# Hybrid decoder trunk with eight experts: the gather of the next tokens and the gate take other places in the queues of ScalarE and VectorE

## The chip, the core and the metric

The kernel runs on one core of one Trainium2 chip. The metric is the device time of one execution, in microseconds (us). Its engines are TensorE (matmuls), VectorE, ScalarE, GpSimd and SyncE; each works through a queue of its own, in order, and they meet only at semaphores. Weights come from HBM by DMA, which SyncE issues.

## The reference

Two layers work on 264 tokens (a prompt of 256, and 8 samples) of width 1024. Each has a mixer (a gated linear recurrence and a second recurrent unit side by side) and a feed-forward part: dense in layer 0, eight experts in layer 1. The change touches only the experts (per expert w1 and w3 are 1024 x 3584, w2 is 3584 x 1024; TOP_K is 2):

```python
def swiglu(h, w1, w3, w2):
    return (jax.nn.silu(h @ w1) * (h @ w3)) @ w2

def moe_ffn(h, router_w, w1, w3, w2):
    t = h.reshape(B * L, D)
    logits = (t @ router_w).astype(f32)
    top_v, top_i = lax.top_k(logits, TOP_K)
    probs = jax.nn.softmax(top_v, axis=-1)
    gates = jnp.sum(jax.nn.one_hot(top_i, N_EXPERTS, dtype=f32) * probs[..., None], axis=1)
    out = jnp.zeros((B * L, D), f32)
    for e in range(N_EXPERTS):
        y = swiglu(t, w1[e], w3[e], w2[e]).astype(f32)
        out = out + gates[:, e:e + 1] * y
    return out.astype(h.dtype).reshape(B, L, D)
```

## The kernel before

All matmuls of weights work in three passes. Each fp32 operand is split into a high part, rounded to the matmul's type, and a low part, what is left; `mm3` (L1368) multiplies high by high, high by low, and low by high.

**Units.** Weights arrive in units of 1 MB, [128 x 2048] each. SyncE loads a unit into one of six buffers `raw`. ScalarE copies it into one of three buffers `w_hi` (`hi`, L499 to L507). VectorE subtracts and writes one of three buffers `w_lo` (`lo`, L791 to L796). TensorE uses both in twelve matmuls. The semaphores of this chain are `landed` (DMA), `hi_made` (ScalarE), `split` (VectorE; it also frees the raw buffer for unit u+6) and `used` (TensorE; it frees `w_hi` and `w_lo` for unit u+3).

**Steps.** An expert takes seven steps, each over 512 of the 3584 hidden columns. A step works through six units, called 4 to 9 after `EX_BASE + 4` to `EX_BASE + 9`: 4 and 5 are w1 of the next step, 6 and 7 its w3, 8 and 9 are w2 of this step. In TensorE's queue (`step`, L1705) a step is: units 4 and 5 (`up_half`), four transposes of the gated activations (`turn`, L1679), units 6 and 7, then units 8 and 9 (`down_half`). ScalarE makes the high parts, the silu (L719) and the high part of the transposed activations `gT` (L723). VectorE makes the low parts, the product with the silu (`gate`, L1270) and the low part of `gT` (L1279). The first units, 0 to 3, stand ahead of the first step.

**Experts.** The tokens of an expert are gathered into 128 slots. Their rows come by an indirect DMA into `xg_tok`. In the last step but one of an expert (`turns` is set) TensorE turns them in eight transposes (`turn_slots`, L1653) behind unit 7 and ahead of unit 8, and raises `xg_turned` behind the last. ScalarE then makes the high part of `xg` in two halves (`gather_high`, L706) and VectorE the low part (`gather_low`, L1255). TensorE waits for both before it goes on to the last step, which begins the next expert's units. In the first step of an expert VectorE also copies the sums of the expert before it out of PSUM (`y_out`, L1263); the copies wait until its last two units are used.

**Order.** Each engine's queue is written out by hand, with loops over experts and over steps. A wait holds back all that stands behind it on its engine. `gate(s, w3_used)` waits until `used` has reached `w3_used`; a larger constant in it means a later unit.

Of the kernel before, what the change touches and what calls it, by code (L numbers as in the profile page):

```python
# [34 lines left out]
D_FF, D_FFE, EXPERTS = 2816, 3584, 8  # L35
# [14 lines left out]
RAW, SPLIT = 6, 3  # L50
# [7 lines left out]
EX_STEPS = D_FFE // 512  # L58
# [6 lines left out]
FF_USED = 2 * FF_STEPS  # L65
# [14 lines left out]
def trunk(nc, x_prompt, x_sample, state_hgrn, state_lru, state_conv, norm1_g, w_in, lower_bounds,  # L80
# [5 lines left out]
    with ctx:  # L86
# [172 lines left out]
        def unit_of(base, i=0):  # L259

            return base % RAW, base % SPLIT, 16 * (base // RAW + 1) + 16 * i, base + RAW * i
# [225 lines left out]
        def _(act):  # L487
# [11 lines left out]
            def hi(base, i=0, done=None):  # L499

                r, s, lands, u = unit_of(base, i)
                act.wait_ge(landed[r], lands)
                if done is not None:
                    act.wait_ge(*done)
                elif u >= SPLIT:
                    act.wait_ge(*freed(u - SPLIT))
                act.activation(w_hi[:, s, :], raw[:, r, :], ACT.Copy).then_inc(hi_made, 1)  # L507
# [165 lines left out]
            with act.Fori(0, (FF_STEPS - 1) // 2) as i:  # L673
                for k in range(2):
                    s = i * 2 + (k + 1)
                    b = FF_BASE + 2 + 3 * k
# [29 lines left out]
            def gather_high(it, half):  # L706

                act.wait_ge(xg_turned, START + it + 1)
                act.activation(xg[:, 0, 4 * half:4 * half + 4, :],  # L709
                               ps[:, 5 + half, :].rearrange("p (c n) -> p c n", c=4),  # L710
                               ACT.Copy).then_inc(xg_hi, 1)

            def unit(j, i):
                hi(EX_BASE + j, i, (used, i * RAW + (FF_USED + j - SPLIT + 1)))

            def silu(s, w1_used):
                act.wait_ge(used, w1_used)
                act.wait_ge(g_done, START + s)
                act.activation(ex_silu[:, :], ps[:, 0, :], ACT.Silu).then_inc(silu_done, 1)  # L719

            def turned_high(s):
                act.wait_ge(g_turned, START + s + 1)
                act.activation(gT[:, 0, :, :].rearrange("p j n -> p (j n)"), ps[:, 2, :],  # L723
                               ACT.Copy).then_inc(gT_hi, 1)

            def step(i, turns=None):


                for j in range(4):
                    unit(4 + j, i)  # L730
                turned_high(i)
                silu(i + 1, i * RAW + (FF_USED + 6))
                unit(8, i)
                unit(9, i)
                if turns is not None:
                    gather_high(turns, 0)
                    gather_high(turns, 1)

            def expert(b, e):
                i = b * BLOCK_STEPS + e * EX_STEPS  # L740
                with act.Fori(1, EX_STEPS - 1) as s:
                    step(i + (s - 1))
                step(i + (EX_STEPS - 2), b * EXPERTS + e + 1)

            def expert_block(b):
                i = b * BLOCK_STEPS
                if isinstance(b, int):
                    gather_high(0, 0)
                    gather_high(0, 1)
                for j in range(3 if isinstance(b, int) else 0, 4):  # L750
                    unit(j, i)
                silu(i, i * RAW + (FF_USED + 2))
                with act.Fori(0, EXPERTS - 1) as e:
                    expert(b, e)
                    step(i + e * EX_STEPS + (EX_STEPS - 1))
                expert(b, EXPERTS - 1)
                unit(4, i + (BLOCK_STEPS - 1))
                unit(5, i + (BLOCK_STEPS - 1))
                turned_high(i + (BLOCK_STEPS - 1))
# [23 lines left out]
        def _(dve):  # L783
# [7 lines left out]
            def lo(base, i=0):  # L791

                r, s, _, u = unit_of(base, i)
                dve.wait_ge(hi_made, u + 1)
                dve.tensor_tensor(w_lo[:, s, :], raw[:, r, :], w_hi[:, s, :].bitcast(F32),  # L795
                                  ALU.subtract).then_inc(split, 1)  # L796
# [402 lines left out]
            def make_pick(it, column):  # L1199

                dve.wait_ge(slots_done, START + it)
                for t in range(3):
                    dve.tensor_scalar(pick[:, t, :], iota[:, :],
                                      place[:, t, bass.ds(column, 1)], None, ALU.is_equal
                                      ).then_inc(pick_ready, 1)
# [49 lines left out]
            def gather_low(it, half):  # L1255

                dve.wait_ge(xg_hi, it * 2 + (half + 1))
                dve.tensor_tensor(xg[:, 1, 4 * half:4 * half + 4, :],
                                  ps[:, 5 + half, :].rearrange("p (c n) -> p c n", c=4),
                                  xg[:, 0, 4 * half:4 * half + 4, :].bitcast(F32), ALU.subtract  # L1260
                                  ).then_inc(xg_lo, 1)

            def y_out(it, i, half, ahead=4):  # L1263

                dve.wait_ge(used, i * RAW + (FF_USED + ahead))
                dve.wait_ge(y_free, START + it)
                dve.tensor_copy(y_f[:, 512 * half:512 * half + 512], ps[:, 3 + half, :]
                                ).then_inc(y_ready, 1)

            def gate(s, w3_used):  # L1270
                dve.wait_ge(used, w3_used)
                dve.wait_ge(silu_done, s + 1)
                dve.wait_ge(g_turned, START + s)
                dve.tensor_tensor(ex_g[:, :], ex_silu[:, :], ps[:, 1, :], ALU.mult
                                  ).then_inc(g_done, 1)

            def turned_low(s):
                dve.wait_ge(gT_hi, s + 1)
                dve.tensor_tensor(gT[:, 1, :, :].rearrange("p j n -> p (j n)"), ps[:, 2, :],  # L1279
                                  gT[:, 0, :, :].rearrange("p j n -> p (j n)").bitcast(F32),  # L1280
                                  ALU.subtract).then_inc(gT_split, 1)

            def step(i, w3_used, it=None, e=None, turns=None):

                lo(EX_BASE + 4, i)
                lo(EX_BASE + 5, i)
                gate(i, w3_used)
                if it is not None:
                    y_out(it, i, 0)
                lo(EX_BASE + 6, i)  # L1290
                if it is not None:
                    y_out(it, i, 1)
                lo(EX_BASE + 7, i)
                turned_low(i)
                lo(EX_BASE + 8, i)
                if it is not None:
                    make_pick(it + 1, e + 1)
                lo(EX_BASE + 9, i)
                if turns is not None:
                    gather_low(turns, 0)  # L1300
                    gather_low(turns, 1)

            def expert(b, e, w3_used):
                it, i = b * EXPERTS + e, b * BLOCK_STEPS + e * EX_STEPS
                step(i, w3_used, it, e)
                for s in range(1, 3):
                    step(i + s, (i + s) * RAW + (FF_USED + 2))
                slot_tokens(it + 1)
                with dve.Fori(4, EX_STEPS - 1) as s:
                    step(i + (s - 1), (i + (s - 1)) * RAW + (FF_USED + 2))  # L1310
                n = i + (EX_STEPS - 2)
                step(n, n * RAW + (FF_USED + 2), turns=it + 1)

            def expert_block(b):
                i = b * BLOCK_STEPS
                if isinstance(b, int):
                    gather_low(0, 0)
                    gather_low(0, 1)
                for j in range(3 if isinstance(b, int) else 0, 4):
                    lo(EX_BASE + j, i)  # L1320
                expert(b, 0, i * RAW + (FF_USED + 4))
                with dve.Fori(1, EXPERTS) as e:
                    n = i + (e * EX_STEPS - 1)
                    step(n, n * RAW + (FF_USED + 2))
                    expert(b, e, (n + 1) * RAW + (FF_USED + 2))
                n = i + (BLOCK_STEPS - 1)
                lo(EX_BASE + 4, n)
                gate(n, n * RAW + (FF_USED + 2))
                lo(EX_BASE + 5, n)
                turned_low(n)  # L1330
                dve.wait_ge(pick_ready, (b * EXPERTS + EXPERTS) * 3 + 3)
                dve.tensor_scalar(place[:, :, :], place[:, :, :], -float(SLOTS), None, ALU.add
                                  ).then_inc(pos_moved, 1)
                dve.wait_ge(pos_moved, b + 1)
# [449 lines left out]
```

## Time and profile before

| | us |
|---|---|
| Median of 3 runs | 1577.41 (1575.99 to 1580.04) |
| The profiled execution's own time | 1575.99 |
| Its span, first to last instruction | 1574.2 |
| TensorE busy with matmuls in the span | 1504.9 |
| VectorE, ScalarE busy | 1255.5, 959.3 |

Times in rows are microseconds from the start of the span, unless marked ns. PE is TensorE's matmuls, PEld its weight loads (they overlap the matmuls), DVE is VectorE, ACT ScalarE, SPq the DMA queue of SyncE. A row of the view of instructions in order of time has: start, length, engine, line, operation, output and inputs with their shapes, how many instructions are merged in it, and in brackets how long the engine stood idle before it and what released it. A matmul's length is modelled and overlaps the next one's; the distance of starts is its pace. A row of the view by windows has: the stretch, its length, the busy time of each engine with the number of its instructions, the granted clock of TensorE (1.00 is 2.4 GHz, 0.50 is 1.2 GHz), the share of the DMA engines' time, and GB/s. A row of the view of waits has: who waited for whom, us in total, times, the longest.

### The profile page before, as it was taken

How to read it: one execution, taken by the hardware profiler on the slowest of the kernel's cores; microseconds unless marked ns; L12 is line 12 of the kernel's file. 1: busy time of each engine (PE TensorE's matmuls, PEld its weight loads, DVE VectorE, ACT ScalarE, POOL GpSimd, SP SyncE). 2: the span in 40 equal slices, each digit the busy share in tenths (PEclk: the TensorE clock that was granted, in tenths of full speed). 3: DMA queues.
4: the chain of work that ended last, by engine and by line, in shares of the span. 5: the costliest groups of instructions: out<-in, count | busy, mean ns of one | idle time of the engine just before them, and what ended most of it. 6: DMA issues, size and time to landing. Idle time of an engine off the chain costs nothing.

```text
span 1574.2 us, 23155 instructions
## 1 busy us (share of the span) xinstructions
PE 1504.9 (96%) x8402; PEld 1301.9 (83%) x8402; DVE 1255.5 (80%) x1228; ACT 959.3 (61%) x803; POOL 63.8 (4%) x63
## 2 busy tenths in 40 slices
PE   6999899998999899999999999999999999999992
PEld 4999899998999778888888888888888888888871
DVE  5887766666687768888888888888888889888884
ACT  4446443435446366777777777777776777677771
POOL 3000100000000100000000000000000000000000
PEclk9999999999998799999999999999999999999996
DMA  9541655544441559999999999999999999999972
GB/s 295 181 135 54 221 198 178 185 160 152 148 135 48 196 188 370 384 348 382 374 361 380 373 353 382 373 357 374 373 362 377 365 367 370 370 366 369 374 267 97
DMA packets 215265, 446.34 MB, mean 284 GB/s; under 512 B 7464, under 2 KB 63200, under 8 KB 214952
## 3 DMA queue, kind: packets, MB, share of 16 engines
q1 hardware_dynamic: 208176, 421.59, 75.0%
q0 software_dynamic: 5904, 21.74, 3.7%
q10 hardware_dynamic: 1136, 2.36, 0.4%
q8 instruction: 31, 0.51, 0.1%
q14 instruction: 18, 0.15, 0.0%
HBM read 433.98 MB, written 11.75 MB: 283 GB/s over the span
## 4 chain that ended last, share of the span: by engine, by line
PE 93%; DVE 4%; DMA 1%; issue 1%; ACT 1%; SPq 0%; DVEq 0%; POOLq 0%
PE ps L1370 28%; PE ps L1372 27%; PE ps L1371 27%; PE ps L1420 2%; PE ps L1683 2%; PE ps L1500 1%; PE ps L1386 1%; PE ps L1520 1%; DVE w_lo L795 1%; PE ps L1614 1%; PE ps L1656 1%; DVE x_tok L1351 0%; PE ps L1509 0%; DVE rstd L813 0%; PE ps L1439 0%
## 5 line engine op out<-in xcount | busy, mean ns | idle before, releaser
L795 DVE TENSOR_TENSOR w_lo<-raw,w_hi 128x2048 fp32r<-128x2048 f32 x401 | 911.6, 2289 | 184.2 <-ACT w_hi L507 177.4
L507 ACT ACTIVATE w_hi<-raw 128x2048 fp32r<-128x2048 f32 x401 | 763.4, 1919 | 242.8 <-PE ps L1372 241.5
L1370 PE MATMUL ps<-w_hi,xg 128*128 128x512 f32 x896 | 359.7, 401 | 2.1 <-ACT xg L709 2.1
L1372 PE MATMUL ps<-w_hi,xg 128*128 128x512 f32 x896 | 355.1, 396 | 0.0
L1371 PE MATMUL ps<-w_lo,xg 128*128 128x512 f32 x896 | 354.8, 396 | 0.0
L1370 PE MATMUL ps<-h_hi,w_hi 128*128 128x264 f32 x736 | 215.8, 293 | 17.3 <-DVE h_lo L822 15.1
L1372 PE MATMUL ps<-h_hi,w_lo 128*128 128x264 f32 x736 | 211.5, 287 | 0.0
L1371 PE MATMUL ps<-h_lo,w_hi 128*128 128x264 f32 x736 | 211.4, 287 | 0.0
L1370 PEld LDWEIGHTS ps<-w_hi,xg 128*128 128x128 f32 x896 | 168.8, 188 | 41.2 <-ACT xg L709 2.3
L1372 PEld LDWEIGHTS ps<-w_hi,xg 128*128 128x128 f32 x896 | 168.7, 188 | 40.8
L1371 PEld LDWEIGHTS ps<-w_lo,xg 128*128 128x128 f32 x896 | 169.0, 189 | 38.0
L1370 PE MATMUL ps<-w_hi,gT 128*128 128x512 f32 x448 | 179.1, 400 | 2.1 <-DVE gT L1279 2.1
L1372 PE MATMUL ps<-w_hi,gT 128*128 128x512 f32 x448 | 177.8, 397 | 0.0
L1371 PE MATMUL ps<-w_lo,gT 128*128 128x512 f32 x448 | 177.7, 397 | 0.0
L1370 PEld LDWEIGHTS ps<-h_hi,w_hi 128*128 128x128 f32 x736 | 141.2, 192 | 19.5 <-issue 16.0
L1371 PEld LDWEIGHTS ps<-h_lo,w_hi 128*128 128x128 f32 x736 | 141.9, 193 | 0.3
L1372 PEld LDWEIGHTS ps<-h_hi,w_lo 128*128 128x128 f32 x736 | 141.2, 192 | 0.0
L1370 PEld LDWEIGHTS ps<-w_hi,gT 128*128 128x128 f32 x448 | 84.6, 189 | 26.6 <-DVE w_lo L795 3.2
L1372 PEld LDWEIGHTS ps<-w_hi,gT 128*128 128x128 f32 x448 | 84.5, 189 | 20.3
L1371 PEld LDWEIGHTS ps<-w_lo,gT 128*128 128x128 f32 x448 | 84.7, 189 | 17.5
L723 ACT ACTIVATE gT<-ps 128x512 fp32r<-128x512 f32 x56 | 33.7, 601 | 74.3 <-PE ps L1683 74.3
L1370 PE MATMUL ps<-ff_hi,w_hi 128*128 128x264 f32 x176 | 50.6, 287 | 0.1
(267 smaller groups left out, 1376.9 us busy)
## 6 DMA issues: line engine op xcount, KB each, us to landing
raw<-in_moe_w_dram SPq DMA_DIRECT2D x336, 1024.0 KB, 7.3
raw<-in_ffn_w_dram SPq DMA_DIRECT2D x33, 1024.0 KB, 5.5
raw<-in_w_in_dram SPq DMA_DIRECT2D x24, 1024.0 KB, 5.9
raw<-in_w_out_dram SPq DMA_DIRECT2D x8, 1024.0 KB, 5.3
hstate<-in_state_hgrn_dram POOLq DMA_DIRECT2D x2, 2048.0 KB, 11.8
out_dram<-hstate POOLq DMA_DIRECT2D x2, 2048.0 KB, 9.2
y_pair<-y_rows POOLq DMA_DIRECT2D x2, 1024.0 KB, 6.3
x_rows<-in_x_prompt_dram SPq DMA_DIRECT2D x1, 1024.0 KB
```

The source lines that it names most:

```text
L507: act.activation(w_hi[:, s, :], raw[:, r, :], ACT.Copy).then_inc(hi_made, 1)
L723: act.activation(gT[:, 0, :, :].rearrange("p j n -> p (j n)"), ps[:, 2, :], ACT.Copy).then_inc(gT_hi, 1)
L795: dve.tensor_tensor(w_lo[:, s, :], raw[:, r, :], w_hi[:, s, :].bitcast(F32), ALU.subtract).then_inc(split, 1)
L1370: pe.matmul(out, l_hi, r_hi, start=start, stop=False)
L1371: pe.matmul(out, l_hi, r_lo, start=False, stop=False)
L1372: return pe.matmul(out, l_lo, r_hi, start=False, stop=stop)
L1386: ins = pe.matmul(ps[:, NORM_BANK[n], 0:T], ones[:, :], sq[:, c, :], start=(c == 0), stop=(c == DC - 1))
L1420: ins = pe.matmul(ps[0:P - half, bank, P * h + half:P * h + P], key[:, h, s:s + P - half], right[:, h, t + half:t + P], start=True, stop=True)
L1500: ins = pe.matmul(ps[:, h, col:col + 1], hstate[:, HEADS * b + h, :], qd[:, h, col:col + 1], start=True, stop=True)
L1520: ins = pe.matmul(ps[:, 5 + b % 3, P * h:P * h + P], v_s[:, h, b:b + 1].broadcast_to([P, P]), ident[:, :], start=True, stop=True)
L1614: ins = pe.matmul(ps[0:n, LOGIT_BANK[t], 0:EXPERTS], hF[:, c, t0:t0 + n], rw[:, c, :], start=(c == 0), stop=(c == DC - 1))
L1683: ins = pe.transpose(ps[:, 2, P * j:P * j + P], ex_g[:, P * j:P * j + P], ident[:, :])
```

## The change

Three things change, all in the expert stage.

1. ScalarE and VectorE take the first half of the gather ahead of unit 9 (before: behind it).
2. VectorE takes the gate ahead of unit 5 (before: behind it).
3. VectorE's loop over the experts is cut at another place: (expert, last step) seven times and then an expert, instead of an expert and then (last step, expert) seven times. With it the gate of every expert's first step gets the constant `FF_USED + 4`; experts 1 to 7 had `FF_USED + 2`.

The first piece is ScalarE's step, the others are VectorE's step and its loop over the experts.

```diff
                 turned_high(i)
                 silu(i + 1, i * RAW + (FF_USED + 6))
                 unit(8, i)
+                if turns is not None:
+                    gather_high(turns, 0)
                 unit(9, i)
                 if turns is not None:
-                    gather_high(turns, 0)
                     gather_high(turns, 1)
...
             def step(i, w3_used, it=None, e=None, turns=None):
 
                 lo(EX_BASE + 4, i)
+                gate(i, w3_used)
                 lo(EX_BASE + 5, i)
-                gate(i, w3_used)
                 if it is not None:
                     y_out(it, i, 0)
...
                 lo(EX_BASE + 8, i)
                 if it is not None:
                     make_pick(it + 1, e + 1)
+                if turns is not None:
+                    gather_low(turns, 0)
                 lo(EX_BASE + 9, i)
                 if turns is not None:
-                    gather_low(turns, 0)
                     gather_low(turns, 1)
...
-                expert(b, 0, i * RAW + (FF_USED + 4))
-                with dve.Fori(1, EXPERTS) as e:
-                    n = i + (e * EX_STEPS - 1)
+                with dve.Fori(0, EXPERTS - 1) as e:
+                    n = i + e * EX_STEPS
+                    expert(b, e, n * RAW + (FF_USED + 4))
+                    n = n + (EX_STEPS - 1)
                     step(n, n * RAW + (FF_USED + 2))
-                    expert(b, e, (n + 1) * RAW + (FF_USED + 2))
+                expert(b, EXPERTS - 1, (i + (EXPERTS - 1) * EX_STEPS) * RAW + (FF_USED + 4))
```

ScalarE's queue in the step with the gather, before, from unit 8 to the next step's unit 4:

```order
L507 ACTIVATE w_hi<-raw 128x2048 [waits used,landed1]
L504 REGISTER_ALU [waits landed2]
L507 ACTIVATE w_hi<-raw 128x2048 [waits used]
L708 ISA
L709 ACTIVATE xg<-ps 128x512 [waits xg_turned] x2
```

The same place now:

```order
L507 ACTIVATE w_hi<-raw 128x2048 [waits used,landed1]
L708 ISA
L709 ACTIVATE xg<-ps 128x512 [waits xg_turned]
L504 REGISTER_ALU [waits landed2]
L507 ACTIVATE w_hi<-raw 128x2048 [waits used]
L709 ACTIVATE xg<-ps 128x512 [waits xg_turned]
```

The high part of unit 9 (the second `w_hi` of both pieces) stood ahead of the wait for `xg_turned` and now stands behind it.

VectorE's queue in the first step of an expert inside the loop, before, from unit 4 (line 795 is the low part, 1274 the gate, 1267 the copy out):

```order
L795 TENSOR_TENSOR w_lo<-raw,w_hi 128x2048 [waits hi_made]
L794 REGISTER_ALU
L795 TENSOR_TENSOR w_lo<-raw,w_hi 128x2048 [waits hi_made]
L1271 REGISTER_ALU
L1272 REGISTER_ALU [waits used]
L1274 TENSOR_TENSOR ex_g<-ex_silu,ps 128x512 [waits g_turned,silu_done]
L1265 REGISTER_ALU
L1266 REGISTER_ALU [waits used]
L1267 COPY y_f<-ps 128x512 [waits y_free]
```

The same place now (each line number is one higher):

```order
L796 TENSOR_TENSOR w_lo<-raw,w_hi 128x2048 [waits hi_made]
L1272 REGISTER_ALU
L1273 REGISTER_ALU [waits used]
L1275 TENSOR_TENSOR ex_g<-ex_silu,ps 128x512 [waits g_turned,silu_done]
L795 REGISTER_ALU
L796 TENSOR_TENSOR w_lo<-raw,w_hi 128x2048 [waits hi_made]
L1267 REGISTER_ALU [waits used]
L1268 COPY y_f<-ps 128x512 [waits y_free]
```

The gate and its wait for `used` moved from behind unit 5's low part to ahead of it.

## Rows read from the trace of the kernel before

**Rows 1.** Windows: PE, PEld, DVE, ACT, POOL, clock, DMA share, GB/s.
```profile
600.00:700.00 100.00, 100.00 (x448) 80.73 (x448) 86.69 (x53) 71.67 (x48) 2.35 (x1) 1.00 1.01 367
```

**Rows 2.** Waits from 560 to 1560 us: total us, times, longest.
```profile
ACT w_hi L507 <- PE ps L1372: 190.2, 205, 5.6
...
PEld ps L1370 <- DVE w_lo L795: 3.8, 11, 2.3
```

**Rows 3.** TensorE in order of time: slot transposes, starts of units 8, 9 and 5.
```profile
672.46 1.03 PE L1656 MATMUL ps<-ident,xg_tok 128*128 128x128 f32 x8
673.25 0.47 PE L1370 MATMUL ps<-w_hi,gT 128*128 128x512 f32 x1
...
676.12 0.40 PE L1370 MATMUL ps<-w_hi,gT 128*128 128x512 f32 x1
676.36 0.40 PE L1371 MATMUL ps<-w_lo,gT 128*128 128x512 f32 x1
...
698.97 0.40 PE L1370 MATMUL ps<-w_hi,xg 128*128 128x512 f32 x1
```

**Rows 4.** ScalarE in order of time: units 8, 9, the gathers, and a first step.
```profile
668.03 3.75 ACT L507 ACTIVATE w_hi<-raw 128x2048 fp32r<-128x2048 f32 x2
673.53 1.09 ACT L709 ACTIVATE xg<-ps 128x512 fp32r<-128x512 f32 x2 [1.75 <-PE ps L1656]
674.51 3.74 ACT L507 ACTIVATE w_hi<-raw 128x2048 fp32r<-128x2048 f32 x2
...
696.37 1.92 ACT L507 ACTIVATE w_hi<-raw 128x2048 fp32r<-128x2048 f32 x1 [0.87 <-PE ps L1372]
```

**Rows 5.** VectorE in order of time: three low parts, and a first step's gate.
```profile
583.15 2.29 DVE L795 TENSOR_TENSOR w_lo<-raw,w_hi 128x2048 fp32r<-128x2048 f32 x1 [0.35 <-ACT w_hi L507]
...
669.99 4.49 DVE L795 TENSOR_TENSOR w_lo<-raw,w_hi 128x2048 fp32r<-128x2048 f32 x2 [1.32 <-ACT w_hi L507]
...
695.53 2.29 DVE L795 TENSOR_TENSOR w_lo<-raw,w_hi 128x2048 fp32r<-128x2048 f32 x1 [0.51 <-ACT w_hi L507]
697.74 0.68 DVE L1274 TENSOR_TENSOR ex_g<-ex_silu,ps 128x512 f32<-128x512 f32 x1
698.34 0.68 DVE L1267 COPY y_f<-ps 128x512 f32<-128x512 f32 x1
```

**Rows 6.** TensorE's weight loads that waited: an ordinary one and the stage's last.
```profile
585.49 0.19 PEld L1370 LDWEIGHTS ps<-w_hi,gT 128*128 128x128 f32 x1 [0.16 <-DVE w_lo L795]
...
1537.51 0.19 PEld L1370 LDWEIGHTS ps<-w_hi,gT 128*128 128x128 f32 x1 [2.27 <-DVE w_lo L795]
```

**Rows 7.** Two gaps of TensorE in order of time, and windows behind gaps.
```profile
38.83 0.39 PE L1370 MATMUL ps<-h_hi,w_hi 128*128 128x264 f32 x1 [2.12 <-ACT key L552]
...
114.80 0.44 PE L1445 MATMUL ps<-ident,zv 128*128 128x128 f32 x2 [1.34 <-DVE sc L930]
...
39.60:42.90 3.30, 3.30 (x17) 3.30 (x17) 1.66 (x1) 2.10 (x3) 0.00 (x0) 0.50 1.10 348
...
114.80:122.00 7.20, 7.20 (x56) 7.07 (x57) 4.11 (x5) 6.43 (x13) 0.00 (x0) 1.00 0.49 151
...
380.90:387.60 6.70, 5.53 (x23) 5.45 (x24) 5.47 (x16) 5.08 (x10) 0.00 (x0) 0.50 0.00 0
...
1538.00:1541.30 3.30, 3.30 (x10) 2.51 (x9) 0.00 (x0) 1.77 (x4) 0.00 (x0) 0.50 0.01 2
```

**Rows 8.** TensorE in order of time behind the stage's last gap.
```profile
1537.54 0.47 PE L1370 MATMUL ps<-w_hi,gT 128*128 128x512 f32 x1 [2.06 <-DVE gT L1279]
1537.85 0.51 PE L1371 MATMUL ps<-w_lo,gT 128*128 128x512 f32 x1
...
1538.58 0.63 PE L1370 MATMUL ps<-w_hi,gT 128*128 128x512 f32 x1
1539.01 0.63 PE L1371 MATMUL ps<-w_lo,gT 128*128 128x512 f32 x1
```

**Rows 9.** DMA issues from 600 to 1500 us: KB each, us to landing.
```profile
raw<-in_moe_w_dram SPq DMA_DIRECT2D x309, 1024.0 KB, 7.3
```

## The prediction

> **What bounds the kernel now.** I read the windows by stage first, then the waits of the expert stage, then one expert boundary instruction by instruction on TensorE, ScalarE and VectorE. The change touches only the expert stage, some 980 us of the span of 1574.2 us. In each of the nine stretches of 100 us from 600 to 1500 us TensorE shows 100.00 us busy at granted clock 1.00; the first of them stands in [rows 1]. Busy overstates a pipelined engine, so I looked at starts: matmuls over a 512-wide operand start 0.23 us apart, without a gap from unit to unit [rows 3]. Twelve make a unit of 2.80 us, six units and four transposes a step of 17.2 us, and 56 steps fill the stage. TensorE has no slack, so every microsecond it stands still there is added to the end, and there is next to nothing to gain.
>
> The other engines follow it closely. The longest waits of the stage are POOL's, which hold nobody, and ScalarE's for TensorE (190.2 us): `w_hi` has three buffers, so the high part of unit u starts only when TensorE has used unit u-3 [rows 2]. A high part takes 1.92 us, the low part that VectorE makes from it 2.29 us. A low part thus comes out about a microsecond before its matmuls. TensorE waited for `w_lo` only 11 times, 3.8 us in all [rows 2], 2.3 us of it once at the very end of the stage. No high part waited for its weights' DMA.
>
> **The change, part by part.** Each step works through units 4 to 9 of the code.
>
> *(a) The first half of the gather goes ahead of unit 9.* In the last-but-one step of each of eight experts, ScalarE now does unit 8, first gather, unit 9, second gather. The gather waits for `xg_turned`, which TensorE gives after unit 7 and the eight slot transposes. In the trace these start at 672.46 us; ScalarE starts its gathers at 673.53 us, after standing idle 1.75 us [rows 3, 4]; the other seven places are alike. Before, both high parts were made ahead of that wait (668.03 to 671.78 us). Now unit 9's stands behind it, and behind it VectorE's low part, for which TensorE waits.
> - First gather at 673.53; the pair holds ScalarE for 0.98 us (what follows it starts at 674.51), so one for 0.49 us: unit 9's high part starts at 674.02 and ends at 675.94.
> - VectorE starts 0.04 us after a high part ends (669.95 to 669.99) [rows 4, 5]: its low part runs 675.98 to 678.27. The first low gather before it, from about 674.15 and 0.6 us long, is out of the way.
> - A weight load held up by a late low part began 0.05 us after it (583.15 + 2.29 = 585.44, load at 585.49) [rows 5, 6]: 678.32. After a real gap the first matmul comes 0.03 us behind its load (1537.51, 1537.54) [rows 6, 8], and its successor follows after 0.31 instead of 0.23 us.
> - Unit 8 starts at 673.25, so unit 9's matmuls were due at 676.12 [rows 3]. They start at 678.35: 2.23 + 0.08 = **2.3 us** lost, eight times: **18.4 us**. Nothing covers it, as the only work issued to TensorE behind unit 9 is unit 9's successors, in order.
>
> Nothing piles up behind it: second gathers, then VectorE's unit 4 from about 678.8 to 681.1, gate to 681.7, unit 5 to 683.9, against matmuls due at 681.2 and 684.0. That just holds. SP's queue loads into six raw buffers, and its DMAs land in 7.3 us [rows 9]; a buffer freed 3.8 us later is still filled before its next use, four units and more on. The second low gather now ends during unit 9, before TensorE asks for it.
>
> *(b) The gate ahead of unit 5.* VectorE makes unit 4, then stands 0.51 us for ScalarE before unit 5 (695.53 us), and only then comes the gate, which holds it for 0.6 us (697.74 to 698.34) [rows 5]. Now the gate fills that hole, and unit 5 comes 0.1 us later. It was ready at 697.82 for matmuls at 698.97 [rows 3, 5], so it has about a microsecond. Behind the gate nothing waits sooner than before. I cost this at nothing; its cover is that hole, and without it the spare microsecond.
>
> *(c) The gate's wait in the first step of an expert.* The loop is rolled so that every expert's first step uses the constant +4. For expert 0 that is the true need. For experts 1 to 7 the old loop passed +2, so the gate now waits for both down units of the step before, two units more. It is queued ahead of unit 5. In the trace the use of unit 9 releases ScalarE at 696.37; the gate then starts there at the earliest, unit 5's low part at 696.97, ending 699.26, while its matmuls were due at 698.97 [rows 3 to 5]. With load and restart that is 0.45 us, and the wait is now one of VectorE's sequencer, which may add 0.1 to 0.2. Expert 0 is the same case, with the use of its unit 3. I take 0.5 us eight times: **4 us**; bounds 0 (were the gate to slip in free) and 6. The two output copies and unit 6 behind it keep their dates.
>
> *(d) The clock.* What does a gap of 2.2 us do to TensorE's clock? Behind the gap of 2.12 us before 38.83, and behind that of 2.06 us before 1537.54, matmuls run at the lower level (1.2 GHz), granted 0.50; behind that of 1.34 us before 114.80 the clock reads 1.00 [rows 7, 8]. After the gap at 1537.54 eight matmuls start 0.43 us apart in place of 0.23 (a pair in [rows 8]): 8 x 0.194 = 1.55 us. My gap is hardly longer than the shortest of those that were followed, and longer than those that were not, so I take six of eight: **9.3 us**. Bounds: 0, and 8 x 3.1 = 25 us were each stretch twice as long: from 380.90 the clock reads 0.50 for 6.7 us [rows 7].
>
> The Trainium skill ("TensorE: Matmul & The Clock Gate", section "HAM oscillation — how this bites in real kernels") has the clock fall after idle gaps longer than the one I forecast. By it term (d) is nought and the sum 1598; the rows, where the level fell behind gaps of 2.06 and 2.12 us, speak against it.
>
> *(e)* The ten short waits for `w_lo` (1.5 us together) might go: -1.5 to 0, taken as 0. Loop branches on VectorE move to another boundary, before unit 4 of the first step, whose low part has about a microsecond to spare too; taken as 0.
>
> **Sum.** 18.4 + 4 + 9.3 = 31.7 us on the profiled execution's own 1575.99 us (span 1574.2): 1607.7 us. That execution is the fastest of the three; against the median, 1577.41, the sum would be 1609.1. I forecast **1608 us**.
>
> **The rivals.**
> - *A: stall without clock.* Gather and gate waits as above, but the clock stays up: 1576 + 22.4 = **1598 us**. For it: the gap before 1537.54 has four short transposes and another short wait just ahead of it, and a lone gap among dense matmuls may do less. Against: the gap of 2.12 us at 38.83 [rows 7]. Chance 0.14.
> - *B: worse.* Low clock after every gap and for longer, or VectorE, which in the next step leaves only about 0.1 us at unit 4, falling further behind: 8 x (2.3 + 0.5 + 3.1) = 47, up to **1623 us**. Against: VectorE is busy 87 of 100 us [rows 1], so it gains 2 us a step. Chance 0.09.
> - *C: not slower.* Were the stage paced by the weights (the DMA engines read as busy throughout, at 367 GB/s [rows 1]), a stop of TensorE would only let the buffers fill, and it would catch up: **1577 us**. It decides from the point where a high part waits for its landing. Against: ScalarE's waits are all for TensorE [rows 2], and matmuls that start 0.23 us apart at full clock leave nothing to catch up with. Chance 0.04. The same time would come out if the change did not do what it says, that is if the transposes were done before ScalarE reached the gather; the 1.75 us that ScalarE stands before it [rows 4] exclude that nearly.
>
> **How the numbers follow.** Forecast 0.73 (1601 to 1614), A 0.14, B 0.09, C 0.04. The range should leave out no more than 0.2: from 1597, which takes in A, to 1618, part of B. A measurement of this kernel can tell about 0.3% (5 us) from no change. Slower holds the forecast, A and B: 0.96; within 0.3% is C, 0.03; faster 0.01, since the only waits that could go are worth 1.5 us.
>
> **What would show it.** Right: TensorE's waits for `w_lo` grow to 16 of size, eight near 2.2 us before unit 9's matmuls, each some 0.9 unit after the slot transposes, and eight under 0.5 us before unit 5 of a first step; between the two gathers on ScalarE stands one `w_hi`; the granted clock reads 0.5 for a few microseconds after most of the eight; ScalarE's wait for the transposes is longer (3.6 us, from 669.9 to 673.5). Wrong: matmuls in one unbroken row across the boundary (C), a clock of 1.00 throughout (A), waits in the steps between (B), or idle of `w_hi` laid to DMA landings.

## The result, and the profile after

| | before | changed |
|---|---|---|
| Median, us | 1578.57 (4 runs) | 1605.43 (4 runs, 1604.41 to 1607.35) |
| The profiled execution's own time, its span | 1575.99, 1574.2 | 1609.2, 1607.5 |
| From the first to the last matmul of the experts | 983.4 | 1012.7 |

The ratio is 1.0173, with a 95% interval of 1.0155 to 1.0192: the change makes the kernel 26.9 us slower. The forecast was 1608 us, the range 1597 to 1618. The profiled execution of the changed kernel is slower than its median by 3.8 us; its expert stage merely starts 4.0 us later (565.13 instead of 561.16 us), which the change cannot touch. So the two traces are compared by the length of the stage, which grew by 29.3 us. The profiled execution of the kernel before is the fastest of its four, 2.6 us under their median; the 26.9 us between the medians are smaller than the growth in the traces by nearly as much.

Waits of the changed kernel's trace from 560 to 1590 us (who waited for whom: us in total, times, longest us). They answer to [rows 2]:

```profile
ACT xg L709 <- PE ps L1659: 30.6, 9, 3.6
PEld ps L1373 <- DVE w_lo L796: 28.7, 25, 2.5
PE ps L1373 <- DVE w_lo L796: 18.7, 16, 2.0
...
DVE ex_g L1275 <- PE ps L1375: 10.9, 8, 1.5
```

TensorE's matmuls now wait 16 times for a low part (eight times before unit 9, eight times before unit 5 of a first step), where before the loads of weights alone had small waits. The last row is new too: eight times the gate stands and waits for TensorE, in the first step of each expert.

The step with the gather in the changed kernel, ScalarE, VectorE and TensorE in order of time (start, length, line, operation, and in brackets the idle time before it and what ended it). It answers to [rows 3] to [rows 5]:

```profile
672.60 1.92 ACT L507 ACTIVATE w_hi<-raw 128x2048 fp32r<-128x2048 f32 x1
678.09 0.60 ACT L709 ACTIVATE xg<-ps 128x512 fp32r<-128x512 f32 x1 [3.58 <-PE ps L1659]
678.58 1.91 ACT L507 ACTIVATE w_hi<-raw 128x2048 fp32r<-128x2048 f32 x1
680.39 0.59 ACT L709 ACTIVATE xg<-ps 128x512 fp32r<-128x512 f32 x1
...
678.72 0.69 DVE L1259 TENSOR_TENSOR xg<-ps,xg 128x512 fp32r<-128x512 f32 x1 [1.88 <-ACT xg L709]
680.52 2.29 DVE L796 TENSOR_TENSOR w_lo<-raw,w_hi 128x2048 fp32r<-128x2048 f32 x1 [1.11 <-ACT w_hi L507]
...
677.02 1.03 PE L1659 MATMUL ps<-ident,xg_tok 128*128 128x128 f32 x8
677.81 0.47 PE L1373 MATMUL ps<-w_hi,gT 128*128 128x512 f32 x1
...
680.45 0.40 PE L1375 MATMUL ps<-w_hi,gT 128*128 128x512 f32 x1
682.87 0.50 PE L1373 MATMUL ps<-w_hi,gT 128*128 128x512 f32 x1 [2.02 <-DVE w_lo L796]
683.20 0.40 PE L1374 MATMUL ps<-w_lo,gT 128*128 128x512 f32 x1
```

Read it from ScalarE. It ends unit 8's high part at 674.5 and stands 3.58 us until the slot transposes (from 677.02) are through. Only behind the first gather comes unit 9's high part (678.58), then its low part (680.52 to 682.81), and TensorE starts unit 9 at 682.87, 2.42 us after the matmul before it, in place of 0.23. The pattern repeats at all eight places (starts 2.41 or 2.42 us apart).

The first step of an expert, VectorE and then TensorE:

```profile
699.56 2.29 DVE L796 TENSOR_TENSOR w_lo<-raw,w_hi 128x2048 fp32r<-128x2048 f32 x1
703.37 0.69 DVE L1275 TENSOR_TENSOR ex_g<-ex_silu,ps 128x512 f32<-128x512 f32 x1 [1.51 <-PE ps L1375]
703.97 2.29 DVE L796 TENSOR_TENSOR w_lo<-raw,w_hi 128x2048 fp32r<-128x2048 f32 x1
...
705.58 0.40 PE L1375 MATMUL ps<-w_hi,xg 128*128 128x512 f32 x1
706.31 0.50 PE L1373 MATMUL ps<-w_hi,xg 128*128 128x512 f32 x1 [0.34 <-DVE w_lo L796]
```

VectorE stands 1.51 us at the gate with unit 5 queued behind it, and unit 5's matmuls start 0.73 us after the one before them, in place of 0.23.

Behind some of the gaps of 2.02 us the clock falls. TensorE in order of time behind the second one, and windows of the changed kernel (stretch, its length, busy PE, PEld, DVE, ACT, POOL, granted clock, DMA share, GB/s) behind the first and second:

```profile
807.95 0.50 PE L1373 MATMUL ps<-w_hi,gT 128*128 128x512 f32 x1 [2.02 <-DVE w_lo L796]
...
809.92 0.63 PE L1375 MATMUL ps<-w_hi,gT 128*128 128x512 f32 x1
810.35 0.63 PE L1373 MATMUL ps<-w_hi,gT 128*128 128x512 f32 x1
...
683.00:690.00 7.00, 7.00 (x31) 5.49 (x32) 7.00 (x5) 4.73 (x3) 0.00 (x0) 1.00 0.80 279
808.40:811.70 3.30, 3.30 (x10) 2.56 (x9) 3.30 (x4) 1.25 (x1) 0.00 (x0) 0.50 0.73 237
```

The granted clock is 1.00 behind the first gap and 0.50 behind the second, where starts are 0.43 us apart. Six of the eight gaps, all but the first and the fourth, are followed so.

### The profile page after: what moved, and what is told of

The parts are those of the page before. It is cut to its first block, busy times and chain, and to the rows that moved or that the text cites. A ratio compares the mean times of both kernels' runs of the same rounds, so it can differ in the third digit from the quotient of the medians.

```text
span 1607.5 us, 23157 instructions
## 1 busy us (share of the span) xinstructions
PE 1520.9 (95%) x8402; PEld 1310.7 (82%) x8402; DVE 1258.0 (78%) x1228; ACT 958.2 (60%) x803; POOL 63.8 (4%) x63
## 4 chain that ended last, share of the span: by engine, by line
PE 90%; DVE 6%; ACT 2%; issue 1%; DMA 1%; DVEq 0%; ACTq 0%; SPq 0%; POOLq 0%
PE ps L1373 27%; PE ps L1374 26%; PE ps L1375 26%; DVE w_lo L796 3%; PE ps L1423 2%; PE ps L1686 2%; PE ps L1503 1%; ACT w_hi L507 1%; PE ps L1389 1%; PE ps L1523 1%; PE ps L1617 1%; PE ps L1659 1%; DVE x_tok L1354 0%; PE ps L1512 0%; DVE rstd L814 0%
## 5 line engine op out<-in xcount | busy, mean ns | idle before, releaser
L1373 PE MATMUL ps<-w_hi,gT 128*128 128x512 f32 x448 | 182.9, 408 | 17.7 <-DVE w_lo L796 16.2
L1374 PE MATMUL ps<-w_lo,gT 128*128 128x512 f32 x448 | 181.0, 404 | 0.0
L1375 PE MATMUL ps<-w_hi,gT 128*128 128x512 f32 x448 | 180.8, 404 | 0.0
L1373 PEld LDWEIGHTS ps<-w_hi,gT 128*128 128x128 f32 x448 | 86.4, 193 | 45.7 <-DVE w_lo L796 21.8
L1375 PEld LDWEIGHTS ps<-w_hi,gT 128*128 128x128 f32 x448 | 86.6, 193 | 20.9
```

The source lines that it names most:

```text
L1373: pe.matmul(out, l_hi, r_hi, start=start, stop=False)
L1374: pe.matmul(out, l_hi, r_lo, start=False, stop=False)
L1375: return pe.matmul(out, l_lo, r_hi, start=False, stop=stop)
```

## The experiments

Theory: the whole cost is (1) unit 9's high part behind the wait for the transposes, (2) unit 5's low part behind a gate that waits two units longer, and (3) the lower clock behind the gaps of (1). Rivals: the new cut of VectorE's loop costs by itself; the gate's new place costs in every step; the clock does nothing.

The table has the median's distance from the kernel before, run beside it, the ratio's interval, the growth of the expert stage in the trace, and the distances between matmul starts before units 9 and 5 that are longer than they should be ("gaps of starts"). The ratio is made from the single runs and not from the two medians, so for the smallest differences the two can differ in sign. "Low" is how many distances between matmul starts in the stage are 0.43 us, that is at the lower clock (14 before, 50 in the changed kernel).

| kernel | time, us | ratio, 95% | stage, us | gaps of starts | low |
|---|---|---|---|---|---|
| changed kernel | +26.9 | 1.0155 to 1.0192 | +29.3 | 8 x 2.42, 7 x 0.74, 0.58 | 50 |
| e1 gather only | +22.6 | 1.0128 to 1.0165 | +24.8 | 8 x 2.41 | 48 |
| e2 first low gather only | +5.7 | 1.0025 to 1.0051 | +7.0 | 8 x 1.21 | 7 |
| e3 both low gathers | +9.6 | 1.0054 to 1.0083 | +12.8 | 8 x 1.81 | 14 |
| e4 both halves, from the changed kernel | +28.1 | 1.0169 to 1.0202 | +29.7 | 8 x 2.90, 7 x 0.74, 0.58 | 29 |
| e5 gate and constant | +4.4 | 1.0022 to 1.0039 | +5.9 | 7 x 0.74, 0.58 | 19 |
| e6 gate, old constant | +1.0 | 0.9988 to 1.0008 | +0.3 | 1 x 0.59 | 14 |
| e7 constant and loop only | 0.0 | 0.9994 to 1.0012 | -0.2 | none | 11 |
| e8 both ends of the stage | -1.8 | 0.9978 to 0.9996 | -3.6 | none | 0 |
| e9 high gather only | +28.2 | 1.0151 to 1.0190 | +28.4 | 8 x 2.41 | 54 |

**e1, the gather alone.**

```diff
+                if turns is not None:
+                    gather_high(turns, 0)
                 unit(9, i)
                 if turns is not None:
-                    gather_high(turns, 0)
                     gather_high(turns, 1)
...
+                if turns is not None:
+                    gather_low(turns, 0)
                 lo(EX_BASE + 9, i)
                 if turns is not None:
-                    gather_low(turns, 0)
                     gather_low(turns, 1)
```

> The kernel before with only the first half of the gather ahead of unit 9, on ScalarE and VectorE; gate, its constants and the loop are the old ones. Theory (stall plus clock): eight gaps before unit 9's matmuls, 2.3 us lost at each = 18 us, and a low-clock stretch behind about six of them, of which one takes the place of the one that the end of the stage had anyway, so 5 x 1.55 = 8 us; no gap before unit 5. Sum +23 to +26 us. Rival (re-rolled loop): if the new cut of VectorE's loop is what costs, this one costs nothing, +0. Rival (waiting alone, the clock does not matter): +18 us.

+22.6 us, 84% of the whole. The theory said 23 to 26; the interval (+20 to +26 us) holds that. The loop of the kernel before is untouched here, so the loop is not what costs these 22.6 us. The interval leaves out the +18 us of a clock without effect; the trace shows it directly, 34 more distances at the lower clock, each 0.19 us longer, 6.6 us.

**e5 to e7, the gate, its constant and the loop.** e5 has the gate ahead of unit 5 and the loop of the changed kernel; e6 the gate alone; e7 the loop and the constant alone. The diffs are the second and the last piece of the change, together, and one each.

> The kernel before with the gate ahead of unit 5 and VectorE's loop cut anew with the constant +4 in every expert's first step; the gather in its old place. Theory: unit 5 of each expert's first step comes late, a distance of matmul starts of 0.74 instead of 0.23 us at eight places = 4.1 us, no clock effect: +4 us, with the gather alone (+22.6) making up the whole change. Rival (the new cut of the loop costs instruction fetches): gaps elsewhere, at the loop's edge before unit 4, and more than 4 us.

> The kernel before with only the gate ahead of unit 5; loop and constants are the old ones, so experts 1 to 7 wait for the gate's own input alone. Theory: the gate fits in the hole before unit 5; one place only (expert 0, whose constant is +4 by need) loses 0.5 us: +0.5 us, within 0.3% of no change. Rival (the gate ahead of unit 5 costs its 0.6 us in each of 56 steps): +34 us; or at each expert's first step: +4 us.

> The kernel before with only the new cut of the loop and the constant +4; the gate stays behind unit 5. Theory: nothing stands behind the longer wait but the copy out, which has the same wait, so no gap of TensorE comes new: 0 us. Rival (the constant costs by itself, 0.5 us at seven places, or the loop's edge does): +3.5 us or more, with gaps before unit 5 or unit 4.

All three came out as the theory says: +4.4 us together, and neither part by itself moves the time (the intervals of e6 and e7 hold 1). The gate alone finds its own input ready and fits in front of unit 5; the longer wait alone has nothing behind it that is due. Only the two together put unit 5 late. (Of the 5.9 us by which e5's stage grew, 1.0 us is a low stretch at its end that was longer than in the kernel before, by five distances.) In e5, TensorE in order of time before unit 5 of expert 1's first step:

```profile
699.96 0.50 PE L1371 MATMUL ps<-w_hi,xg 128*128 128x512 f32 x1 [0.34 <-DVE w_lo L795]
```

With e1, the parts make 22.6 + 4.4 = 27.0 us; the whole is 26.9.

**e2, e3 and e9: which half of the gather costs, and how long a gap must be for the clock.** e9 has only ScalarE's part of e1. e2 has only VectorE's. e3 goes further:

```diff
+                if turns is not None:
+                    gather_low(turns, 0)
+                    gather_low(turns, 1)
                 lo(EX_BASE + 9, i)
-                if turns is not None:
-                    gather_low(turns, 0)
-                    gather_low(turns, 1)
```

> The kernel before with only ScalarE's first high gather ahead of unit 9's high part; VectorE keeps unit 9's low part ahead of both low gathers. Theory: VectorE's first low gather stood in a time in which VectorE waited for ScalarE anyway, so ScalarE's half is the whole gap: eight distances of 2.42 us before unit 9's matmuls as with both, and the same time as the run with both, +20 to +25 us. Rival (the two halves share the cost, VectorE's share is the 5.7 us measured for it alone): +17 us and gaps shorter by 0.6 us or more.

> The kernel before with only VectorE's first low gather ahead of unit 9's low part; ScalarE's order is the old one, so unit 9's high part is made early. Theory: VectorE waits for the first high gather (673.53 + 0.60), then low gather 0.6 us, then unit 9's low part to 677.04 instead of 676.12 less its lead: 1.1 us lost eight times = 8.6 us, the idle gap of TensorE is 0.9 us and no low clock follows: +8 to +9 us. Rival (the clock falls behind every gap): +8.6 + 8 x 1.55 = +21 us. Rival (only ScalarE's place of the gather matters): +0.

> As the one before, but both low gathers of VectorE ahead of unit 9's low part. Theory: 0.6 us more at each of eight places, 1.7 us lost = 13.6 us, idle gap about 1.5 us. Whether the clock falls behind a gap of that length the kernel before does not show (1.34 us did not, 2.06 us did): +14 us without, up to +25 us with it at all eight.

The gaps of e2 and e3, TensorE in order of time before unit 9, first of e2, then the window behind it; then the same of e3:

```profile
679.12 0.50 PE L1371 MATMUL ps<-w_hi,gT 128*128 128x512 f32 x1 [0.81 <-DVE w_lo L795]
...
679.20:686.00 6.80, 6.80 (x30) 5.41 (x31) 6.80 (x5) 3.96 (x3) 0.00 (x0) 1.00 0.84 276
```

```profile
681.61 0.50 PE L1370 MATMUL ps<-w_hi,gT 128*128 128x512 f32 x1 [1.40 <-DVE w_lo L795]
...
681.70:688.00 6.30, 6.30 (x27) 5.09 (x28) 6.19 (x4) 2.86 (x3) 0.00 (x0) 1.00 0.83 294
```

Behind gaps of 0.81 us (eight) and 1.40 us (eight) the clock stays at 1.00. The gaps have the forecast length to 0.1 us: a distance of 1.21 us against 0.23 is 1.0 us, and with the slower restart 1.1. The stage grew by 7.0 instead of 8.6 us in e2, because the low stretch that the kernel before has at the end of the stage did not come in this execution (7 low distances, not 14), though the gap of 2.06 us in front of it is still there. The times came out lower still, 5.7 and 9.6 us; the interval of e2 (4 to 8 us) reaches to the trace's figure, that of e3 (8.5 to 13.1 us) also. e3's own forecast of 14 us is above its interval, and e2's of 8 to 9 us touches only the upper edge.

e9 settles that ScalarE's half makes the whole gap: 2.41 us with VectorE's order left as it was. I had expected e1's time, +20 to +25 us, and got +28.2 us. The intervals of the two times overlap (+24 to +30 here, +20 to +26 for e1), but the stages in the traces differ by 3.6 us. Most of that lies at the end of the stage. In e9 the last transposes start 1.52 us after the matmul before them, where e1 has no gap, and the gap behind them is 2.34 us between starts and not 1.91: 1.7 us. Six more distances at the lower clock are 1.2 us, and one unit 4 came 0.5 us late.

Two things differ there. e9 makes both low gathers behind unit 9's low part, which puts the gate of the last step 0.6 us later. And in e9 the clock did not fall behind the last gap before unit 9, in e1 it did. e2 tells the two apart, since it has e1's order of VectorE and a clock that stayed up. The end of the stage in e2 (TensorE, the last transposes and the matmul behind them, and the window behind that), then the same place in e1 with the window of its unit 9:

```profile
1545.41 0.63 PE L1684 MATMUL ps<-ident,ex_g 128*128 128x128 f32 x4 [0.54 <-DVE ex_g L1274]
1548.11 0.47 PE L1371 MATMUL ps<-w_hi,gT 128*128 128x512 f32 x1 [2.06 <-DVE gT L1279]
...
1548.20:1553.50 5.30, 5.30 (x23) 4.31 (x24) 0.00 (x0) 2.13 (x4) 0.00 (x0) 1.00 0.02 6
```

```profile
1563.85 1.05 PE L1685 MATMUL ps<-ident,ex_g 128*128 128x128 f32 x4
1566.40 0.47 PE L1372 MATMUL ps<-w_hi,gT 128*128 128x512 f32 x1 [1.50 <-DVE gT L1280]
...
1561.40:1564.70 3.30, 3.30 (x11) 2.44 (x9) 3.30 (x3) 0.13 (x1) 0.00 (x0) 0.50 0.00 0
```

With the clock up, TensorE is through unit 9 early and stands 0.54 and 2.06 us for VectorE. With the low clock its unit 9 takes about 4.0 us in place of 2.9, and it then stands only the 1.50 us. So the last low stretch is nearly free: it fills time in which TensorE would have waited. Of e9's 1.7 us, about 0.6 is VectorE's order and 1.1 the clock that stayed up. VectorE's half of the gather is thus no part of the cost; by the traces it gives 0.6 us back at the end of the stage, and the 0.5 us of the one late unit 4.

**e4, e10, e11: a longer gap.**

e4 is the changed kernel with one more edit; e10 is e4 profiled once more, e11 is e1 profiled once more.

```diff
                 if turns is not None:
                     gather_high(turns, 0)
+                    gather_high(turns, 1)
                 unit(9, i)
-                if turns is not None:
-                    gather_high(turns, 1)
...
                 if turns is not None:
                     gather_low(turns, 0)
+                    gather_low(turns, 1)
                 lo(EX_BASE + 9, i)
-                if turns is not None:
-                    gather_low(turns, 1)
```

> The changed kernel with both halves of the gather ahead of unit 9, on ScalarE and VectorE. Theory: 0.49 us more of ScalarE at each of eight places, 2.8 us lost = 22 us, gate 4 us, and the clock falls behind seven or eight of the longer gaps, net 6 or 7 x 1.55 = 9 to 11 us: +35 to +37 us over the kernel before. Rival (the clock's part does not depend on the gap): +31 us.

The gap grew as worked out, to 2.90 us between starts, eight times. The clock did not follow: it fell behind four gaps, every second one, not seven or eight. So e4 is only 1.2 us slower than the changed kernel and not 8 or more; at +28.1 us its median is under the rival's 31 too, which its interval (+27 to +32) still holds. In e4, TensorE before unit 9 of expert 0, the window behind it, and the window behind the next expert's:

```profile
681.12 0.50 PE L1371 MATMUL ps<-w_hi,gT 128*128 128x512 f32 x1 [2.50 <-DVE w_lo L795]
...
681.20:688.00 6.80, 6.80 (x30) 5.48 (x31) 6.69 (x4) 4.03 (x3) 0.00 (x0) 1.00 0.84 303
806.70:809.50 2.80, 2.80 (x7) 2.22 (x8) 2.80 (x3) 1.19 (x1) 0.00 (x0) 0.50 0.58 158
```

A gap of 2.50 us leaves the clock at 1.00 the first time and is followed by 0.50 the second. I took it that the place of the gap in time decides, and that another execution would show other gaps followed:

> The same kernel as the one with both halves of the gather ahead of unit 9, profiled once more. In the first profile four of eight gaps of 2.9 us between matmul starts were followed by the low clock, every second one, against six of eight behind the shorter gaps of the changed kernel. Theory (where a gap falls in time decides, beside its length): the set or the number of followed gaps differs between executions of one kernel, while all gaps stay 2.9 us. Rival (the number belongs to the kernel): the same four.

> The same kernel as the first gather run, profiled once more. In the first profile the six last of eight gaps were followed by the low clock. Theory (where a gap falls in time decides): another set or number in this execution, with the same gaps of 2.41 us. Rival (the number belongs to the kernel): the six last again.

That theory fell as I had put it. e10 shows the same four gaps followed, e11 the same six, the last six of eight. But e9 has gaps of the same 2.02 us as e1 and the first six followed, not the last six:

```profile
680.08 0.79 PE L1371 MATMUL ps<-w_hi,gT 128*128 128x512 f32 x1 [2.02 <-DVE w_lo L796]
...
680.10:683.40 3.30, 3.30 (x8) 2.62 (x9) 3.30 (x4) 1.68 (x1) 0.00 (x0) 0.50 0.64 187
```

So length is not all that decides: equal gaps are not followed alike in kernels that differ only in VectorE's order. Within one kernel the set came back in both repetitions. What beside the length decides stays open.

**e8, the ends of the stage.** In the kernel before there are two gaps of 2.06 us that no change here made: before the first expert matmul, and before the last two units [rows 8]. Both can be cut.

```diff
-                if isinstance(b, int):
-                    pe.wait_ge(xg_hi, 2)
-                    pe.wait_ge(xg_lo, 2)
                 for j in range(4):
+                    if isinstance(b, int) and j < 2:
+                        pe.wait_ge(xg_hi, j + 1)
+                        pe.wait_ge(xg_lo, j + 1)
                     up_half(EX_BASE + j, i, j // 2, j % 2)
...
                 gate(n, n * RAW + (FF_USED + 2))
-                lo(EX_BASE + 5, n)
                 turned_low(n)
+                lo(EX_BASE + 5, n)
```

> The kernel before with two changes at the ends of the stage: TensorE's very first unit waits for the first half of the gather only, and at the end of the last expert VectorE makes the low part of gT ahead of the last unit's low part. Theory: each takes 0.6 us out of a gap (2.06 to about 1.5 us before the first unit, 2.07 to 1.5 us before the last two units), and as a gap of 1.6 us was not followed by the low clock at eight places in the run with both low gathers first, each may save a stretch of 1.55 us too: -1.2 to -4 us. Rival (the low clock comes at those places whatever the gap): -1.2 us. Either is under what the times can tell apart from no change with ease; the gaps and the clock in the trace decide.

e8, TensorE's first expert matmul, that behind the last transposes, and the windows behind both:

```profile
563.40 0.47 PE L1370 MATMUL ps<-w_hi,xg 128*128 128x512 f32 x1 [1.46 <-ACT xg L709]
...
1537.75 0.48 PE L1370 MATMUL ps<-w_hi,gT 128*128 128x512 f32 x1 [1.50 <-DVE gT L1279]
...
563.40:570.00 6.60, 6.60 (x28) 5.34 (x29) 2.02 (x2) 3.44 (x3) 0.00 (x0) 1.00 0.00 1
1537.80:1543.10 5.30, 5.30 (x23) 4.30 (x24) 2.09 (x2) 2.74 (x4) 0.00 (x0) 1.00 0.03 6
```

Both gaps shrank by 0.6 us, to 1.46 and 1.50 us, and both low stretches are gone: not one low distance in the stage, which is 3.6 us shorter. The time is 1576.09 us against 1577.84 us, ratio 0.9987 with an interval of 0.9978 to 0.9996: faster than the kernel before, if by little. That the shorter gaps took the clock's fall away is well borne out at the start of the stage, where the first matmuls run at the lower clock in each of the twelve other traces, all behind a gap of 2.05 or 2.06 us (in e7 the clock was low already before it). At the end it is less sure: e2 shows an unchanged gap of 2.06 us that was not followed either, one of seven traces that have it there. On the other side the same place has a gap of 1.50 us in the changed kernel, e1, e4, e10 and e11, and none of the five was followed, though there a low stretch stands a few microseconds ahead of it.

## Why the prediction was right, and where it missed

The mechanism was right in the main: the stall before unit 9, the late unit 5 and the lower clock behind the gaps are all there. The closeness of 1608 to 1605.43 us is in part luck. The rise was forecast at 31.7 us and is 26.9 between the medians; the sum stood on the fastest execution of the kernel before, 2.6 us under the median, and that took back about half of the excess.

- **(a), the stall:** 18.4 us forecast. Measured: eight distances of 2.42 us where 0.23 was due, and 0.08 us at each restart, 8 x 2.27 = 18.2 us. ScalarE's wait of 3.58 us (3.6 forecast), the one `w_hi` between two gathers, and the restart at 0.06 us behind the low part are as worked out. e9 shows that ScalarE's half alone makes it.
- **(b), the gate's place:** nothing, and e6 measures nothing.
- **(c), the constant:** 4 us, and e5 measures 4.4. The surcharge of a wait that VectorE's sequencer carries was guessed at 0.1 to 0.2 us, and is 0.16: inside the loop the distance is 0.74 us; in expert 7, which stands outside the loop, it is 0.58. The same use of unit 9 that releases the gate releases ScalarE: inside the loop ScalarE starts at 703.21 and the gate at 703.37, in expert 7 both start at 1461.29.
- **(d), the clock:** this is the term that was mis-sized. Six of eight gaps were followed, as I had taken. But I added them gross. The kernel before has a low stretch of its own at the end of the stage, after 1537.54; in the changed kernel the last gather's gap brings the low clock just before, and the end has none, behind a gap that is now 1.50 us. The net is five stretches, each of about seven low distances and not the eight of the sum: 36 more low distances of 0.194 us, 7.0 us in place of 9.3.
- **The end of the stage** was not in the sum. Before, the last transposes started 0.90 us after the last matmul of the step, and the next matmul 2.34 us after them; in the changed kernel the transposes follow at once and the second gap is 1.78 us, about 1.2 us given back. e2 shows the reason: with the same order of VectorE and the clock up, both gaps are there (0.94 and 2.34 us between starts). The low stretch behind the last gap before unit 9 keeps TensorE busy while VectorE catches up, so most of that stretch costs nothing. That overlap is what (d) left out. With (a) 18.2, (c) 4.7 with restarts, (d) 7.0 and this -1.2 the parts come to 28.7 us of the 29.3 in the trace.
- **(e):** the loop's edge costs nothing (e7). Of the ten short waits of weight loads eight are still there, 0.15 to 0.17 us each.
- **Rivals:** A (no clock) is out by the rows and by e1's interval. B is out: the clock fell behind six gaps and not all, for one stretch each, and VectorE did not fall further behind; one unit 4 came 0.5 us late in e9, none in the changed kernel. C is out: no high part waited for its DMA, which landed in 6.7 us.

The reason for six of eight was weak. I took it from the length of the gap, and e4, where 2.50 us were followed four times of eight, shows that length alone does not order it. That the count of six was met is no proof of the reason.

The Trainium skill ("TensorE: Matmul & The Clock Gate", section "HAM oscillation — how this bites in real kernels") has the clock fall only behind gaps longer than any of the expert stage. The traces disagree: 2.02 us between dense matmuls was enough in six of eight places, in three kernels.

## What to carry to other kernels

Where one engine has no gap at all, look in the queues that feed it for what stands behind each wait, not for busy shares: moving 0.6 us of work ahead of the last weights to be prepared cost 2.3 us each time, because the wait moved with it and those weights had only about a microsecond to spare. A loop rolled tighter with one common constant is safe only if nothing that is due stands behind the wait. A gap that is shortened can give back more than its own length: two cut from 2.06 to 1.46 and 1.50 us were no longer followed by the low clock, and the stage got 3.6 us shorter. And a stretch at the low clock is not always lost time: where TensorE would next wait for VectorE, it costs little.

## What the runs showed of the hardware

- The granted clock stayed at 1.00 behind eight gaps of 0.81 us (e2), eight of 1.40 us (e3) and those of 1.46 and 1.50 us (e8), also behind the gap of 1.50 us at the end of the stage in five other traces. It was 0.50 behind the gap of 2.06 us at the stage's end in six of the seven traces that have it. It fell behind six of eight gaps of 2.02 us (changed kernel, e1, e9, e11) and four of eight of 2.50 us (e4 and e10). I had not expected the longer gaps to be followed less often.
- A low stretch behind a gap cost what the kernel before shows: about seven matmuls starting 0.43 in place of 0.23 us apart, 1.4 us.
- The gate's wait costs VectorE 0.16 us more inside the loop, where it stands in the sequencer behind register instructions, than outside it, where it stands on the instruction (gate 1.51 against 1.34 us idle in the changed kernel).
